# Hybrid decoder layer on eight cores: joint first transfers of x and key weights, another order of the last FFN tile and of the output

### What does this kernel compute?

```python
h    = modulate(rmsnorm(x, norm1_g), shift1, scale1)          # (S=1024, D=1024)
u, q, k, v = split(h @ w_in)                                  # 512 columns each
y_pool = pool_mixer(u)                                        # causal window means, a small linear map
o    = stick_breaking_attention(rms(q), rms(k), v)            # 8 heads of 64, strictly causal
x    = x + gate1 * (concat(y_pool, rms(o)) @ w_out)
h2   = modulate(rmsnorm(x, norm2_g), shift2, scale2)
gate, val = split(causal_depthwise_conv(h2 @ w_up))           # 2 x 2816 columns, width 3
x    = x + gate2 * ((silu(gate) * val) @ w_down)
```

### What was edited?

- The first two depth tiles of joint x and of the key weights come together: `xk[k]` is an array of 128 rows of 4 KB whose first half is x and second half the key weights. The list begins with ada 0, xk 0, ada 1, xk 1, wv 0: two issues fewer, the same bytes. They land in the room of `k_rows` 0 to 3, so that `joint_low` of these two no longer subtracts in place, and `key_raw(0)` gets a wait for the two shift products that read the key weights there.
- `key_raw(0)` and `key_raw(1)` stand ahead of `x_high(4)` on ScalarE.
- For the last FFN tile (21), `wd_hi` and `wd_lo` stand ahead of `conv_base` and `taps` of its gate half.
- VectorE does gated 0 to 3 and then residual 2 and 3; GpSimd does residual 0 and 1. The count by which `gated` learns that the down products are done changes by one; the order of the products does not.
- The short description of the change also names products of ones. The diff changes no matmul that reads the tile `ones` (L1190, L1256, L1339, L1410).

```diff
-    s = [("ada", 0), ("xj", 0), ("wk", 0), ("ada", 1), ("xj", 1), ("wk", 1), ("wv", 0)]
+    s = [("ada", 0), ("wk", 0), ("ada", 1), ("wk", 1), ("wv", 0)]
...
+        ring += [at(f"x_and_key{n}", [P, CH], F32, k_at + 4 * CH * n) for n in range(LONE)]
+        ring += [at(f"w_key{n}", [P, CH], F32, z_at + 4 * CH * (n - 1)) for n in range(LONE, len(PIECES))]
...
+                elif chunk[0] == "wk" and chunk[1] < LONE:
+                    src = xk[chunk[1]]
...
-            for j in (0, 2):
+            for j in range(2):
                 pool.wait_ge(s_fin, j + 1)
                 residual(g_, j).then_inc(s_rows[j], 1)
...
             def joint_high(n):
-                act.wait_ge(s_xj[n], 16)
+                act.wait_ge(*(arrived(("wk", n)) if n < LONE else (s_xj[n], 16)))
...
             def key_raw(b):
                 act.wait_ge(s_k, b + 1)
+                if b == 0:
+                    act.wait_ge(s_shk, LONE)
...
             own_squares()
+            key_raw(0)
+            key_raw(1)
             x_high(4)
-            for b in range(JOINT):
-                key_raw(b)
+            key_raw(2)
+            key_raw(3)
...
             for f in range(FT):
+                if f == FT - 1:
+                    wd_high(f)
                 conv_base(f, 0, up_ps(f, 0), cgate, s_gate)
                 if f:
                     ff_high(f - 1)
+                if f < FT - 1:
+                    wd_high(f)
...
             for f in range(FT):
+                if f == FT - 1:
+                    wd_low(f)
                 taps(f, 0, cgate)
                 if f:
                     ff_low(f - 1)
+                if f < FT - 1:
+                    wd_low(f)
...
-            gated(0)
-            gated(1)
-            dve.wait_ge(s_fin, 2)
-            residual(v_, 1).then_inc(s_rows[1], 1)
-            gated(2)
-            gated(3)
-            dve.wait_ge(s_fin, 4)
-            residual(v_, 3).then_inc(s_rows[3], 1)
+            for j in range(QUARTERS):
+                gated(j)
+            for j in (2, 3):
+                dve.wait_ge(s_fin, j + 1)
+                residual(v_, j).then_inc(s_rows[j], 1)
```

More of the change, by code:

```diff
@@ L135 @@
 ROWS_IN = ("x", "xj", "xr")
-W_ROWS = [c for c in STREAM if c[0] not in ROWS_IN and c != ("wk", 1)]
-W_ROW = {**{c: n for n, c in enumerate(W_ROWS)}, ("wk", 1): W_ROWS.index(("wk", 0))}
+W_ROWS = [c for c in STREAM if c[0] not in ROWS_IN and c not in (("wk", 0), ("wk", 1))]
+W_ROW = {c: n for n, c in enumerate(W_ROWS)}
 OWN_SLOT = {("xr", 5): 1, ("xr", 6): 0, ("xr", 7): 1, ("out", 0): 0, ("out", 1): 1}
@@ L142, with hybrid_layer @@
 KEY_HOMES = 8
-def hybrid_layer(nc, w, cb, crow, xb, xr, xo, first, par, tab, tab2, pw, out):
+def hybrid_layer(nc, w, cb, crow, xk, xb, xr, xo, first, par, tab, tab2, pw, out):
     with ExitStack() as ctx:
@@ L280, in hybrid_layer @@
         s_ownnorm, s_hown = sem("own_x_normed"), sem("h_own_ready")
-        s_xj, s_xin = [sem(f"joint_x_in{n}") for n in range(len(PIECES))], {b: sem(f"x_in{b}") for b in range(JOINT, NB)}
+        s_xj, s_xin = {n: sem(f"joint_x_in{n}") for n in range(LONE, len(PIECES))}, {b: sem(f"x_in{b}") for b in range(JOINT, NB)}
         s_xhi, s_xlo = sem("x_hi_ready"), sem("x_split")
@@ L743, in ff_high, with wd_high @@
                 a_.activation(ff_hi[f % (DOWN_LAG + 1)][:, :], ff[f % 2][:, :], ACT.Identity).then_inc(s_ffhi, 1)
[L745 to L748, removed]
+            def wd_high(f):
                 act.wait_ge(*arrived(("down", f)))
@@ L752, in _ @@
                 a_.activation(wd_hi[f % (DOWN_LAG + 1)][:, :], raw(("down", f)), ACT.Identity).then_inc(s_wdhi, 1)
+            for f in range(FT):
+                if f == FT - 1:
+                    wd_high(f)
+                conv_base(f, 0, up_ps(f, 0), cgate, s_gate)
+                if f:
+                    ff_high(f - 1)
+                if f < FT - 1:
+                    wd_high(f)
                 act.wait_ge(s_conv, 2 * f + 1)
@@ L1138, in ff_low, with wd_low @@
                                  ALU.subtract).then_inc(s_fflo, 1)
[L1140 to L1143, removed]
+            def wd_low(f):
                 dve.wait_ge(s_wdhi, f + 1)
@@ L1147, in _ @@
                                  ALU.subtract).then_inc(s_wdlo, 1)
+            for f in range(FT):
+                if f == FT - 1:
+                    wd_low(f)
+                taps(f, 0, cgate)
+                if f:
+                    ff_low(f - 1)
+                if f < FT - 1:
+                    wd_low(f)
                 if f in SUMS_IN_FFN:
@@ L1432, in up, with down @@
                 mm.then_inc(s_gate if half == 0 else s_val, 1)
-            def down(f, halves=range(2)):
+            def down(f, pieces=((0, 512), (512, 1024))):
                 pe.wait_ge(s_wdlo, f + 1)
@@ L1437, in down @@
                 parts = ((ff_hi, wd_hi), (ff_hi, wd_lo), (ff_lo, wd_hi))
-                for h in halves:
+                for lo, end in pieces:
+                    h = lo // 512
                     for j, (a, b) in enumerate(parts):
@@ L1442, in down @@
                             pe.wait_ge(s_fflo, f + 1)
[L1443 removed]
+                        mm = t_.matmul(ps[:, KP + h, lo - 512 * h:end - 512 * h], a[n][:, :], b[n][:, lo:end],
                                        start=(f == 0 and j == 0), stop=(f == FT - 1 and j == 2))
[L1445 removed]
+                    if f == FT - 1 or (h and f < FT - DOWN_LAG):
                         mm.then_inc(s_down, 1)
@@ L1461, in _ @@
                     down(f - DOWN_LAG)
-            for h in range(2):
+            for piece in ((0, 512), (512, 1024)):
                 for f in range(FT - DOWN_LAG, FT):
-                    down(f, (h,))
+                    down(f, (piece,))
 def tiles(a, k):
@@ L1489, in lay_out @@
     w = np.stack([chunk(*c).reshape(P, CH) for c in W_ROWS])
+    first_keys = tiles(w_in[0:LONE * P, DP + HALF:DP + 2 * HALF], LONE)
     col = lambda a: np.asarray(a).reshape(-1, P).T
@@ L1507, in lay_out, with core_arrays @@
     first = np.eye(P, dtype=np.float32)
-    return w, head, crow, first, par, tab, pw
-def core_arrays(n, xT, par, tab):
+    return w, first_keys, head, crow, first, par, tab, pw
+def core_arrays(n, xT, first_keys, par, tab):
     last_a = n // 2
@@ L1518, in core_arrays @@
     joint = tiles(np.concatenate([xT[:, P * b:P * b + P] for b in block_of[:JOINT]], 1), KT)
-    xb = np.stack([joint[:, 2 * j:2 * j + 2, :].reshape(P, CH) for j in range(KT // 2)] +
+    xk = np.stack([np.concatenate([joint[:, k, :], first_keys[:, k, :]], 1) for k in range(LONE)])
+    xb = np.stack([joint[:, 2 * j:2 * j + 2, :].reshape(P, CH) for j in range(1, KT // 2)] +
                   [tiles(xT[:, P * b:P * b + P], KT).reshape(P, CH) for b in block_of[JOINT:NB]])
@@ L1552 @@
     from concourse.bass_utils import run_bass_kernel_spmd
-    w, cb, crow, first, par, tab, pw = lay_out(inputs)
+    w, first_keys, cb, crow, first, par, tab, pw = lay_out(inputs)
     xT = np.ascontiguousarray(np.asarray(inputs["x"])[0].T)
```

28 lines of the change are left out of this document (12 added, 16 removed).

### What did one profiled run look like?

The page is one execution under the profiler, slowest core; times in us unless marked ns, Lnnn a source line. Parts: engine busy times, 40 slices in busy tenths (PEclk is TensorE's granted clock), DMA queues, the critical chain, the costliest instruction groups (busy, mean ns, idle before and its releaser), DMA issues.

```text
span 297.6 us, 5277 instructions; the slowest of 8 cores (292.9 to 297.6 us)
## 1 busy us (share of the span) xinstructions
PE 280.5 (94%) x1894; PEld 247.7 (83%) x1894; DVE 228.3 (77%) x469; ACT 150.3 (51%) x349; POOL 2.8 (1%) x8
## 2 busy tenths in 40 slices
PE   5399999898999999999999998999999999999993
PEld 1388888687798877888889998999999999999992
DVE  1488798999685979997798587887687677668474
ACT  4343514765765697846453344645353635454440
POOL 1000000000000000000000000000000000000001
PEclk9999999999999999999999999999999999999999
DMA  5999999999989981989989999999999999999202
GB/s 112 293 315 334 301 336 324 327 324 313 313 250 285 311 304 49 264 241 282 344 300 268 301 330 336 325 349 322 296 326 333 332 320 337 303 325 330 86 1 70
DMA packets 24219, 83.42 MB, mean 280 GB/s; under 512 B 2817, under 2 KB 3841, under 8 KB 24194
## 3 DMA queue, kind: packets, MB, share of 16 engines
q1 hardware_dynamic: 24194, 83.10, 88.3%
HBM read 82.56 MB, written 0.52 MB: 279 GB/s over the span
## 4 chain that ended last, share of the span: by engine, by line
PE 63%; DMA 16%; DVE 8%; ACT 5%; SPq 5%; issue 3%; DVEq 0%; ACTq 0%
PE ps L1203 27%; PE ps L1184 10%; PE ps L1443 9%; DMA x_raw<-xb 6%; DMA ring<-w 5%; DMA w_key<-w 5%; SPq L471 3%; PE ps L1212 3%; PE ps L1214 3%; PE ps L1213 3%; DVE ring L776 2%; PE ps L1290 2%; PE ps L1453 1%; PE ps L1273 1%; ACT x_hi L534 1%
## 5 line engine op out<-in xcount | busy, mean ns | idle before, releaser
L1203 PEld LDWEIGHTS ps<-h,ring 128*128 128x128 f32 x672 | 78.6, 190 | 1.6
L1203 PE MATMUL ps<-h,ring 128*128 128x132 f32 x672 | 78.9, 276 | 0.0
L776 DVE SCALAR_TENSOR_TENSOR ring<-ring,c_row 128x1024 f32<-128x1024 f32 x48 | 57.6, 1219 | 5.4 <-ACT c_row L511 3.2
L735 ACT ACTIVATE cgate<-ps,params 128x128 f32<-128x128 f32 x22 | 10.1, 458 | 53.5 <-PE ps L1203 49.6
L1124 DVE SCALAR_TENSOR_TENSOR cgate<-ps,params,cgate 128x128 f32<-128x128 f32 x44 | 15.4, 351 | 22.6 <-ACT cgate L735 21.8
L1146 DVE TENSOR_TENSOR wd_lo<-ring,wd_hi 128x1024 fp32r<-128x1024 f32 x22 | 27.0, 1226 | 5.0 <-ACT wd_hi L752 4.9
L752 ACT ACTIVATE wd_hi<-ring 128x1024 fp32r<-128x1024 f32 x22 | 23.0, 1046 | 0.0
L1443 PE MATMUL ps<-wd_hi,ff_hi 128*128 128x512 f32 x44 | 19.2, 436 | 0.5 <-ACT ff_hi L743 0.5
L1212 PE MATMUL ps<-wk_hi,xj_hi 128*128 128x512 f32 x32 | 13.6, 424 | 5.8 <-DVE wk_lo L794 5.8
L1443 PE MATMUL ps<-wd_hi,ff_lo 128*128 128x512 f32 x44 | 17.4, 395 | 0.0
L1443 PE MATMUL ps<-wd_lo,ff_hi 128*128 128x512 f32 x44 | 17.3, 392 | 0.0
(11 more groups left out here) (178 smaller groups left out, 573.8 us busy)
## 6 DMA issues: line engine op xcount, KB each, us to landing
ring<-w SPq DMA_DIRECT2D x124, 512.0 KB, 17.4
ring<-xr SPq DMA_DIRECT2D x5, 512.0 KB, 15.5
w_value<-w SPq DMA_DIRECT2D x4, 512.0 KB, 16.2
x_raw<-xb SPq DMA_DIRECT2D x4, 512.0 KB, 7.0
w_u<-w SPq DMA_DIRECT2D x4, 512.0 KB, 16.9
xj_raw<-xb SPq DMA_DIRECT2D x3, 512.0 KB, 17.1
w_key<-w SPq DMA_DIRECT2D x3, 512.0 KB, 18.8
rows<-xr SPq DMA_DIRECT2D x3, 512.0 KB, 9.7
```

What stands on the lines that cost most here:

```text
L735: a_.activation(runs(dst[f % 2][:, :]), own_rows(src), ACT.Identity, scale=c_("conv_w", 2 * 2 * FT + j, 2 * 2 * FT + j + 1), bias=c_("conv ...
L776: v_.scalar_tensor_tensor(out=src, in0=src, scalar=1.0, in1=c_row[:, :], op0=ALU.mult, op1=ALU.mult, accum_out=mod_sum[:, n:n + 1]).then_i ...
L1203: mm = t_.matmul(dst, raw(chunk, k), moving(k), start=(k == 0), stop=(k == KT - 1))
```

### What were the times without the change?

| | us |
|---|---|
| median of 3 runs | 298.12 (298.01 to 298.48) |
| the profiled execution, its own time | 299.42 |
| its span, slowest core (core 7) | 297.6 |
| spans of the eight cores | 297.1, 295.8, 292.9, 296.4, 295.8, 297.1, 296.2, 297.6 |
| TensorE busy on core 7 | 280.5 (94%) |
| VectorE busy | 228.3 (77%) |
| ScalarE busy | 150.3 (51%) |
| moved by DMA | 83.42 MB, mean 280 GB/s |

### What was predicted before the run?

TensorE was taken as the bound over the long run, with the load stream setting the time near 73 us. Last tile 0.48 + output 0.22 + front 0 = 0.70 us off 298.12 gave 297.4, range 297.1 to 297.8, chance 0.50.

### Did it help?

The edit hardly moved the run time (-0.37%).

| | before | after |
|---|---|---|
| median of 20 runs each, us | 298.61 | 297.21 |
| ratio, with its 95% interval | 1 | 0.9963 (0.9950 to 0.9976) |
| the profiled execution, its own time, us | 299.42 | 296.38 |
| its span, slowest core, us | 297.6 (core 7) | 294.6 (core 6) |
| spans of the eight cores, us | 292.9 to 297.6 | 292.6 to 294.6 |

By the ratio the change makes the kernel 1.1 us faster, 0.4% (0.0037 of 298.6); the two medians lie 1.40 us apart. The forecast was 0.70 us.

The account below looks back on a forecast made before the run.

Parts of the forecast that it names:

- Last tile: Near the end: value half's taps no longer wait for the last down weights' low part; 0.48 us earlier.
- Output: Kernel's end: VectorE's last two residuals run alone at 0.33 us each, after GpSimd's; 0.22 us won.
- The rival that they stay long: Output: residuals do not get shorter, or GpSimd's second slips into residual 2; gain 0.23 us, 297.9; chance 0.14.
- The front's gain: Before 73 us: changes to loads and ScalarE's order, hidden in the query-weight wait; worth what the stream gains, taken as 0.
- ScalarE's order: Near 53 us: the 1.17 us wait before the mean squares goes, given back at 73 us; costed at nothing.
- Joint transfers: Start: TensorE starts 0.63 us later less the stream's gain, hidden in the query-weight wait near 73 us; worth 0.
- lower bound that was taken for the stream: Loads at the start: bytes are what counts, not row count, so fewer rows save nothing; 0 taken.
- the rival of a faster stream: Loads: longer rows gain 1.2 us, half the 2.3 us upper bound, moving the 73.05 us wait; 296.2; chance 0.25.
- The slower rival: From 4 to 14 us: first joint transfers hold up the stream, 6.1 us in place of 3.9; 299.6; chance 0.11.
- The products of ones: Named in the change's description but left by the diff; no term and no chance given.

Follow-up runs that it names:

- e_tile: The kernel before with only the last FFN tile's new order; median 314.60 us against 315.05 before on the same chip.
- r_end: The kernel before with the new last-tile and output orders, old transfers and old ScalarE order; 296.49 us against 297.19 before, ratio 0.9985 (0.9967 to 1.0003).
- r_nojoint: The changed kernel with separate x and key-weight transfers as before; ratio 0.9409 at unlike clocks; full-clock cores' mean span 293.36 us against 293.76 before.
- r_after: The changed kernel, unchanged, measured again on the full-clock chip; 296.08 us against 297.19 before, ratio 0.9957 (0.9941 to 0.9973).
- r_front: The changed kernel with the old last-tile and output orders; 296.90 us against 297.19 before, ratio 0.9991 (0.9970 to 1.0012).
- e_rows2k: The changed kernel with each joint transfer cut into two of 256 KB with 2 KB rows; 319.75 us against 320.56 before on the same chip.
- r_rows2k: The changed kernel with each joint transfer cut into two with 2 KB rows, at full clock; 296.13 us against 297.19 before, ratio 0.9966.
- e_out: The kernel before with only the new order of the output's gated quarters and residuals; median 314.83 us against 315.05 before on the same chip.

### Why was the prediction right and where it was wrong?

**Last tile, 0.48 us.** Right. The taps start 0.50 us behind their base in place of 0.98, on the changed kernel and in `e_tile`. The cover of the moved work held: the high part could start at 282.59, when its buffer came free, and the low part ended at 284.90, just as the gate half's taps (284.83) came up. On the average of the eight cores the last base stands 3.18 us ahead of the first gated quarter in `r_end`, and 3.65 before.

**Output, 0.22 us.** Right in the sum, but by errors that cancel, which is luck. A residual alone costs 0.37 us and not 0.33, 0.08 less for the two, and the stores take back 0.09 us. Against both stands that the last two residuals begin 1.95 us after the first gated quarter (309.65 - 307.70), where the forecast's own times have 293.9 - (292.25 - 0.48) = 2.13. Gated 2 starts 1.28 us after it and not 1.38, and the residuals start 0.67 us behind gated 2, not 0.75. Its mechanism, that VectorE's residual had been waiting for GpSimd, is borne out: 0.75 us for two in place of 0.72 to 0.80 for one. The rival that they stay long falls.

**Both together:** 0.70 us forecast, 0.70 (0.08) measured in `r_end`.

**The time itself.** 297.4 us was forecast and 297.21 measured, closer than the parts deserve. The forecast took 0.70 from a median of 3 runs, 298.12. The 20 runs have 298.61, from which it would have been 297.9, above the forecast's own 297.1 to 297.8. The front's gain, which was put at nothing, and chance between executions make up for it.

**ScalarE's order, nothing.** The wait of 1.17 us did go. But the prediction took it for a standing wait, and no core of `r_end`, which has the old order, has it. Where it stood, x block 4 had come late: ScalarE, which waits for its transfer, began on it at 51.7 us on the average of the cores, and at 50.0 in `r_end`.

**Joint transfers, nothing.** This step failed, in two places. "So TensorE starts 0.63 later, less what the stream gains": it starts 0.5 us earlier on the average, since the joint transfer is complete about 1 us before the separate key weights were, and the two high parts behind one arrival cost 0.53 us. And "TensorE ... waits there for the same transfer", the step by which all gains ahead of 73 us were given back: it rested on one profiled execution with late loads. Its own time, 299.42 us, was 1.3 us above the median, and this was used to scale the sum instead of to doubt it. With the old transfers the waits near 73 us are 0.13 us on the average of the cores in `r_end`, not 1.15. In `r_nojoint` they are 0.29. With the joint ones and TensorE ahead they are 0.22 in `r_after`, 0.60 in `r_front` and 0.79 in the first profile after, so a part of the lead is still given back there, and 0.25 to 0.41 us of the 0.5 arrive at the end.

**Bytes, not rows.** The lower bound that was taken for the stream as a whole was right: rows of 1, 2 and 4 KB give the same time to within the errors of 0.1 to 0.2 us, and the last piece of x moves by 0.2 us. The Trainium skill, page "DMA: Bandwidth & Descriptors", section "Where 436 GB/s comes from", puts the limit of a load from HBM at about 358 GB/s per core. The slices of the earlier trace rows all lie under it, but stretches of 2 and 4 us in the earlier trace rows reached 379 and 367, so over short stretches the measurement goes beyond it. At the start the rates of those rows were 172 GB/s (4 to 6 us) and 271 GB/s (8 to 12 us), so that limit does not account for the start of core 7. The same page's preference for large transfers, which stood beside the rival of a faster stream, does not show over the kernel: cutting them in four costs 0.04 us of the median.

**The rivals.** The stream's gain of 1.2 us did not come, though the total of 1.1 us could be read so at first sight; the pair of profiled executions even differs by 3.0 us in the span. The slower rival fell: the first joint transfers arrive earlier. The products of ones are all still there, as expected.

**What brings the first megabyte in earlier.** Not the row length or the number of transfers alone: `e_rows2k` and `r_rows2k` have both as in the kernel before, four transfers of 256 KB with rows of 2 KB, and among these loads they differ from it only in where the bytes lie and in the semaphore that x and key weights now share. The traces show what differs while the first loads come in. With separate transfers, two neighbouring cores share the stream unevenly; with the joint array they do not. From 7 to 9 us, cores 0 and 1 of `r_end`, and then of `r_after` (the last number is GB/s):

```profile
7.00:9.00 2.00, 0.00 (x0) 0.00 (x0) 1.69 (x4) 1.94 (x3) 0.00 (x0) 1.00 1.00 389
7.00:9.00 2.00, 0.00 (x0) 0.00 (x0) 1.51 (x3) 1.01 (x1) 0.00 (x0) 1.00 0.83 146
```

```profile
7.00:9.00 2.00, 0.00 (x0) 0.00 (x0) 1.57 (x4) 1.99 (x3) 0.00 (x0) 1.00 0.98 320
7.00:9.00 2.00, 0.00 (x0) 0.00 (x0) 1.50 (x3) 1.13 (x2) 0.00 (x0) 1.00 1.03 309
```

Over all profiled executions, in GB/s (pairs are cores 0 and 1, 2 and 3, 4 and 5, 6 and 7):

| | 7 to 9 us, mean of the cores | slower, faster core of a pair | 2 to 10 us | 11 to 20 us |
|---|---|---|---|---|
| separate transfers, 6 | 254 (234 to 268) | 176, 333 | 203 | 339 |
| joint, 4 KB rows, 5 | 307 (293 to 319) | 296, 318 | 234 | 327 |
| joint, shorter rows, 3 | 295 (283 to 312) | 270, 320 | 228 | 333 |

In the six executions with separate transfers, the faster cores of the pairs start TensorE at 10.86 us on the average and the slower ones at 11.53 (in `e_out` it is the other way round); with the joint ones of 4 KB rows the average is 10.69. So the lead of the joint transfers goes for the most part with the slower core of each pair no longer falling behind; behind 11 us the separate transfers are the faster ones (339 against 327) and catch up. **Open** is why: the joint array changes the place of the bytes both in HBM and in SBUF, and no run here moves one without the other. Row length may have a part in the first microseconds, since the start with shorter rows lies midway (10.95), 0.25 us from either, with single executions up to 0.3 us apart; it is not shown.

### What carries over to other kernels?

Before work is called hidden behind a wait, the wait should be looked for on all cores and in more than one execution, above all when the profiled execution is slower than the median. When all cores load at once, look at the rate of neighbouring cores side by side: the mean of one core hides an uneven share. At the tail of this kernel the sum from single rows held to a tenth of a microsecond, though single terms were off by as much: move what does not depend on the last product ahead of it, and give VectorE its two-input SBUF operations when GpSimd is done with its own. A change of 0.2 to 0.4% is best measured by the average of all cores' spans, whose error at the full clock was a third to a half of that of the slowest core.

### What did the runs show of the hardware?

**VectorE behind GpSimd.** VectorE's sum of two SBUF tiles (128x256) started 0.21 us after GpSimd's (from 292.83 to 293.56) and ended 0.28 us after it, 0.80 in all; alone it takes 0.37 (0.75 for two). Its product of PSUM and SBUF beside GpSimd's sum stays at 0.38 (0.76 for two, in the changed kernel, with GpSimd busy from 289.89 to 291.31). The Trainium skill, page "SBUF — State Buffer", section "Who interferes with whom", has a VectorE instruction with two SBUF inputs contend with a GpSimd instruction that reads SBUF, and one with at most one SBUF input not (outside its 2-port modes). The trace agrees with both: the first ended 0.28 us behind GpSimd's, so three quarters of its 0.37 still lay ahead of it then, and the second kept its 0.38.

**The first loads.** Of the same first bytes in the same order, the part that TensorE needs first was complete by 9.64 us on the average when x and key weights lay in two arrays, and by 8.61 when they lay in one. In the first case two neighbouring cores got 176 and 333 GB/s from 7 to 9 us, in the second 296 and 318. Rows of 1 KB in place of 4 KB cost nothing that shows in the time (319.81 and 319.77 us).
